# Decay factors of a lane's next chunk made between levels 2 and 3 of the chunk's inverse, with the mask added in place

**Trace summary.** The page is one execution under the profiler, slowest core; times in us unless marked ns, Lnnn a source line. Parts: engine busy times, 40 slices in busy tenths (PEclk is TensorE's granted clock), DMA queues, the critical chain, the costliest instruction groups (busy, mean ns, idle before and its releaser), DMA issues.

```text
span 2191.5 us, 37069 instructions; the slowest of 8 cores (2156.7 to 2191.5 us)
## 1 busy us (share of the span) xinstructions
PE 1818.2 (83%) x12592; PEld 1094.6 (50%) x12592; DVE 1092.2 (50%) x1864; ACT 816.3 (37%) x1759; POOL 279.6 (13%) x265
## 2 busy tenths in 40 slices
PE   3668857788877878775697799999999999999995
PEld 2445544555555556553243455555464646464552
DVE  4657767776677544553155233333333242423258
ACT  3667856777887644432144100101010101010122
POOL 1011111112232322221000000000000000000000
PEclk9889977999999978886898899999999999999998
DMA  9333461343333353324754567757675757575937
GB/s 205 36 58 58 88 140 37 45 55 55 49 49 49 64 83 69 78 39 62 153 188 95 101 111 99 142 66 128 78 135 69 118 84 121 88 103 93 140 89 257
DMA packets 237852, 206.87 MB, mean 94 GB/s; under 512 B 7251, under 2 KB 222547, under 8 KB 231141
## 3 DMA queue, kind: packets, MB, share of 16 engines
q0 software_dynamic: 168544, 105.45, 37.8%
q1 hardware_dynamic: 69128, 99.05, 15.2%
HBM read 283.49 MB, written 27.75 MB: 142 GB/s over the span
## 4 chain that ended last, share of the span: by engine, by line
PE 57%; DVE 12%; issue 10%; DMA 10%; ACT 9%; POOL 1%; DVEq 0%; ACTq 0%; SPq 0%; POOLq 0%; another core or an unknown queue 0%
PE pb L692 19%; PE pb L705 18%; PE pb L663 8%; PE pb L746 3%; DMA wbuf<-w_up 3%; DVE arena L1015 2%; DMA hT<-w_out 2%; DMA arena<-xall 2%; DVE arena L1305 2%; PE pb L889 1%; DVE arena L1058 1%; PE pb L893 1%; ACT arena L1547 1%; ACT arena L1504 1%; PE pb L837 1%
## 5 line engine op out<-in xcount | busy, mean ns | idle before, releaser
L663 PE MATMUL pb<-hT,wbuf 128*128 128x388 bf16 (+6 forms) x2688 | 538.3, 334 | 6.4 <-DVE hT L1077 4.9
L692 PE MATMUL pb<-arena,wbuf 128*128 128x347 bf16 (+1 forms) x3072 | 461.6, 314 | 28.6 <-DMA wbuf<-w_up 26.4
L705 PE MATMUL pb<-wbuf,arena 128*128 128x512 bf16 x1920 | 420.5, 379 | 9.6 <-DVE arena L1331 9.6
L692 PEld LDWEIGHTS pb<-arena,wbuf 128*128 128x128 bf16 x3072 | 301.9, 99 | 188.1 <-issue 32.5
L1635 ACT ACTIVATE arena<-pb 128x347 bf16<-128x347 f32 (+1 forms) x192 | 88.4, 461 | 807.2 <-PE pb L692 807.2
L663 PEld LDWEIGHTS pb<-hT,wbuf 128*128 128x128 bf16 x2688 | 258.3, 104 | 115.3 <-issue 36.6
L705 PEld LDWEIGHTS pb<-wbuf,arena 128*128 128x128 bf16 x1920 | 185.6, 98 | 240.8 <-issue 20.8
L1331 DVE TENSOR_TENSOR arena<-arena 128x347 bf16<-128x347 bf16 (+1 forms) x192 | 65.4, 342 | 354.0 <-ACT arena L1635 353.5
L1015 DVE SCALAR_TENSOR_TENSOR arena<-pb,pvec_sb,arena 128x384 f32<-128x384 f32 (+1 forms) x360 | 202.3, 567 | 9.7 <-ACT arena L1422 1.5
L1305 DVE SCALAR_TENSOR_TENSOR arena<-arena,pb 128x512 bf16<-128x512 bf16 x192 | 129.9, 681 | 74.0 <-PE pb L893 73.4
L1593 ACT ACTIVATE arena<-pb 128x512 bf16<-128x512 f32 x192 | 113.1, 591 | 106.7 <-PE pb L889 105.9
(11 more groups left out here) (253 smaller groups left out, 2088.1 us busy)
## 6 DMA issues: line engine op xcount, KB each, us to landing
wbuf<-w_up POOLq DMA_DIRECT2D x32, 1024.0 KB, 12.7
wbuf<-w_down POOLq DMA_DIRECT2D x30, 1024.0 KB, 9.1
wbuf<-w_in POOLq DMA_DIRECT2D x28, 1024.0 KB, 10.6
arena<-xall SPq DMA_DIRECT2D x24, 1024.0 KB, 8.9
arena<-gcd SPq DMA_DIRECT2D x32, 256.0 KB, 4.2
arena<-st_gdn SPq DMA_DIRECT2D x16, 512.0 KB, 4.1
y_mid<-arena SPq DMA_DIRECT2D x8, 1024.0 KB, 4.7
arena<-st_gdn SPq DMA_DIRECT2D x32, 256.0 KB, 7.3
```

The costliest lines, as they stand in the source:

```text
L663: ins = e.matmul(out=pb[b["ph"]][:, 0:n], lhsT=wbuf[s["unit"] % NW][:, kc * 256 + s["j"] * 128:kc * 256 + (s["j"] + 1) * 128], rhs=hT[:, k ...
L692: ins = e.matmul(out=pb[b["ph"]][:, 0:s["n"]], lhsT=wbuf[s["unit"] % NW][:, kc * 256 + s["j"] * 128:kc * 256 + (s["j"] + 1) * 128], rhs=hT ...
L705: ins = e.matmul(out=pb[b["ph"]][0:r, 0:n], lhsT=src[:, kc, s["t"] * 128:s["t"] * 128 + r], rhs=w[:, kc * n:(kc + 1) * n], start=(kc == 0) ...
```

**Old kernel.**

| what | value |
|---|---|
| time, median of 3 runs | 2203.18 us (2194.8 to 2393.53) |
| profiled execution, its own time | 2193.13 us |
| its span on the slowest core (core 1) | 2191.5 us |
| spans of the 8 cores | 2156.7 to 2191.5 us |
| mean granted TensorE clock, by core | 0.924 to 0.930 |
| busy: TensorE (PE), VectorE (DVE), ScalarE (ACT), GpSimd (POOL) | 1818.2, 1092.2, 816.3, 279.6 us |
| TensorE busy in 620 to 680 us | 47.69 of 60 us |
| TensorE busy in 740 to 800 us | 44.16 of 60 us |

**Reference program.**

```python
gc = jnp.cumsum(g, axis=-1)
decay = jnp.exp(jnp.where(tril, gc[..., :, None] - gc[..., None, :], -jnp.inf))
kb = k * beta[..., None]
lmat = jnp.where(strict, jnp.einsum('bhncd,bhnsd->bhncs', kb, k) * decay, 0.0)
a_mat = lmat + jnp.eye(CHUNK, dtype=jnp.float32)
rhs = jnp.concatenate([v * beta[..., None], kb * jnp.exp(gc)[..., None]], axis=-1)
sol = lax.linalg.triangular_solve(a_mat, rhs, left_side=True, lower=True)
u, w = sol[..., :DV], sol[..., DV:]
intra = jnp.where(tril, jnp.einsum('bhncd,bhnsd->bhncs', q, k) * decay, 0.0)

def step(s, inp):
    qi, ki, ui, wi, gci, ai = inp
    v_new = ui - jnp.einsum('bhcd,bhde->bhce', wi, s)
    o = jnp.einsum('bhcd,bhde->bhce', qi * jnp.exp(gci)[..., None], s) + jnp.einsum('bhcs,bhse->bhce', ai, v_new)
    g_last = gci[..., -1]
    s = s * jnp.exp(g_last)[..., None, None] + jnp.einsum(
        'bhcd,bhce->bhde', ki * jnp.exp(g_last[..., None] - gci)[..., None], v_new)
    return s, o
```

**Patch.**

`Em` is dropped: the mask is added into `Ep` itself, and `IL` and `Wb` get memory of their own. The items `gk` (the products kg and qg on GpSimd), `gD`, `gQ` and `gf` of a chunk, which stood behind level 5, now stand ahead of level 3. The waits and the tables that count the signals follow: the mask add waits for `Eb` of the same chunk instead of level 5 of the lane's previous chunk, and the load of `Ep` waits for `DTB` of the lane's previous chunk.

```diff
--- before.py
+++ after.py
@@ -40,11 +40,12 @@
 
 
 LEV = range(6)
-PE_A = ["K", "I"] + [x + str(l) for l in LEV for x in "WZ"] + ["D"]
-PE_B = PE_A + ["Q"]
+WZ = lambda *levels: [x + str(l) for l in levels for x in "WZ"]
+PE_A = ["K", "I"] + WZ(0, 1, 2) + ["D"] + WZ(3, 4, 5)
+PE_B = ["K", "I"] + WZ(0, 1, 2) + ["D", "Q"] + WZ(3, 4, 5)
 AC = ["IL"] + ["W%d" % l for l in LEV]
-DV_A = ["A"] + ["Z%d" % l for l in LEV] + ["kd"]
-DV_B = ["A"] + ["Z%d" % l for l in LEV] + ["kd", "intra"]
+DV_A = ["A", "Z0", "Z1", "Z2", "kd", "Z3", "Z4", "Z5"]
+DV_B = ["A", "Z0", "Z1", "Z2", "kd", "intra", "Z3", "Z4", "Z5"]
 OG_A = ["kg"]
 OG_B = ["kg", "qg"]
 FA = ["E", "DTB"]
@@ -233,13 +234,15 @@
         n1 = [("gK", n) + bank(gd, V_(n, "A")), ("gI", n) + bank(ga, A_(n, "IL"))]
         n2 = []
         for l in LEV:
+            if l == 3:
+
+                n2 += [("gk", n), ("gD", n) + bank(gd, V_(n, "kd"))]
+                if main:
+                    n2.append(("gQ", n) + bank(gd, V_(n, "intra")))
+                if n + 2 < 32:
+                    n2.append(("gf", n + 2))
             (n1 if l < 3 else n2).append(("gW", n) + bank(ga, A_(n, "W%d" % l)) + (l,))
             (n1 if l < 3 else n2).append(("gZ", n) + bank(gd, V_(n, "Z%d" % l)) + (l,))
-        n2 += [("gk", n), ("gD", n) + bank(gd, V_(n, "kd"))]
-        if main:
-            n2.append(("gQ", n) + bank(gd, V_(n, "intra")))
-        if n + 2 < 32:
-            n2.append(("gf", n + 2))
         return n1, n2
 
     def chain(self, n):
@@ -489,15 +492,13 @@
         h4 = lambda ap: ap.rearrange("p (h i) -> p h i", h=4)
         KT, VT, QT = ([h4(a1b(4096)) for _ in H2] for _ in range(3))
         wpl = arena1b[:, 2 * 8192:2 * 9216].rearrange("p (g c n) -> p g c n", g=4, c=2)
-        Ep, Em, IL, Wb = [], [], [], []
+        Ep, IL, Wb = [], [], []
         Eb, DTB, DTBs, At, kg, qg, kd, intra = ([] for _ in range(8))
         Yt = [a1b(512) for _ in range(4)]
         for lane in H2:
             Ep.append(a1f(512))
-            o = off[0]
-            Em.append(a1f(512))
-            IL.append(arena1b[:, 2 * o:2 * o + 512])
-            Wb.append(arena1b[:, 2 * o + 512:2 * o + 1024])
+            IL.append(a1b(512))
+            Wb.append(a1b(512))
             for lst in (Eb, DTB, DTBs, At, kg, qg, kd, intra):
                 lst.append(a1b(512))
         Xb, yb, osq, qsq = (a1b(512) for _ in range(4))
@@ -1544,7 +1545,7 @@
                     if n >= 2:
                         e.wait_ge(gd[l], V_(n - 2, "intra", "A"))
                     for h in range(4):
-                        ins = e.activation(out=DTB[l][:, h * 128:(h + 1) * 128], in_=Em[l][:, h * 128:(h + 1) * 128], func=AF.Exp,
+                        ins = e.activation(out=DTB[l][:, h * 128:(h + 1) * 128], in_=Ep[l][:, h * 128:(h + 1) * 128], func=AF.Exp,
                                            bias=bia[part][:, ws(n) + h:ws(n) + h + 1])
                     ins.then_inc(fa[l], 1)
                 elif k == "sB":
@@ -1749,9 +1750,8 @@
                     n = it[1]
                     part, g, c, l = where(n)
                     e.wait_ge(ge[l], 16 * (n // 2 + 1))
-                    if n >= 2:
-                        e.wait_ge(gp[l], P_(n - 2, "Z5"))
-                    e.tensor_tensor(out=h4(Em[l]), in0=h4(Ep[l]), in1=bc4((negi if part else negs)[:]), op=ALU.add).then_inc(fo[l], 1)
+                    e.wait_ge(fa[l], FA_(n, "E"))
+                    e.tensor_tensor(out=h4(Ep[l]), in0=h4(Ep[l]), in1=bc4((negi if part else negs)[:]), op=ALU.add).then_inc(fo[l], 1)
                     if part:
                         e.wait_ge(fa[l], FA_(n, "DTB"))
                         if n >= 18:
@@ -1841,8 +1841,7 @@
                     part, g, c, l = where(n)
                     e.wait_ge(gc_d, 16 * (part + 1))
                     if n >= 2:
-                        e.wait_ge(fa[l], FA_(n - 2, "E"))
-                        e.wait_ge(fo[l], FO_(n - 2, "Em"))
+                        e.wait_ge(fa[l], FA_(n - 2, "DTB"))
                     src = gcd[part].ap()[ws(n):ws(n) + 4, :].rearrange("h t -> (h t)").unsqueeze(0).to_broadcast([128, 512])
                     e.dma_start(out=Ep[l], in_=src).then_inc(ge[l], 16)
 
```

**Forecast.** The prediction took TensorE, in fixed order and the longest engine from roughly 250 to 1000 us, to bound the kernel: 2203 - 21 - 6 + 5, about 2180 us, range 2150 to 2208.

**After the run.** The edit cost 2.1% of the run time.

| | kernel before | changed kernel |
|---|---|---|
| time, median (lowest to highest) | 2226.03 us (2194.8 to 2393.53, 4 runs) | 2245.87 us (2243.36 to 2321.11, 4 runs) |
| ratio to the kernel before, 95% interval | | 1.0209 [1.016, 1.0259] |
| profiled execution, its own time | 2193.13 us | 2246.5 us |
| its span, slowest core | 2191.5 us (core 1) | 2244.8 us (core 2) |
| chunks 0 to 15 | 407.9 us | 454.4 us |

The kernel is slower by 2.1% (interval 1.6 to 2.6%). The ratio leaves out runs that a slower state of a die disturbed, so it isn't the quotient of the medians. The last two lines are read from the traces: from the first K product (the first product of a chunk) of chunk 0 (at 106.6 and 108.3 us) to that of chunk 16 (514.5 and 562.7), and from there to the last product that updates the state (1013.6 and 1059.7).

What follows compares the result with a forecast made beforehand.

Steps and rivals of the forecast that it cites:

- That the wait for A would go: At the seam between two chunks: nearly all of TensorE's 21.7 us wait for A goes; 21 us taken off.
- That level 3 would wait less for level 2: Two products now between levels 2 and 3: 5 to 8 of the 46.8 us wait for the subtraction go.
- That the mask add would be free of its old wait, with nothing added: At the chunk seam: mask add (1.48 us) needn't wait for level 5 of the lane's previous chunk; no instruction added.
- That projections between the items would give slack, at a price of 5 us: In the middle of the inverse: ScalarE copies level 3 some 6 us after A; mostly slack, charged 5 us.
- The rival: ScalarE's block stops TensorE at level 3 in every chunk: 2.5 us net over 30 chunks, about 2250 us; chance 0.07.

**Why the prediction was wrong.**

**The main cause.** With the mask added in place, GpSimd's mask add must wait until ScalarE has made the first exponential from the same buffer. ScalarE works in order, meets the four masked exponentials next, and stands until the mask is there: it is idle 51.7 us ahead of them over the chunk work, 49.1 us of it for the mask, where it was 12.1. Adding just that wait to the kernel before, with nothing moved, made it slower by 1.56% (ratio 1.0156, interval 1.0104 to 1.0209); giving the changed kernel a buffer of its own for the masked sums took it from 1.0209 to 0.9912 of the time before; the same wait put into that kernel brought it back to 1.0145. In the middle of the inverse, what lies behind the stand in ScalarE's order is the copy of level 3's W, so TensorE's Z products waited 113.7 us for ScalarE's copies, 18.4 before.

**That the wait for A would go.** The prediction said that nearly all of TensorE's 21.7 us at the seam of two chunks would go. Right: 1.6 us stayed.

**That level 3 would wait less for level 2.** The prediction took 5 to 8 us for that. The W products' wait for VectorE's subtraction fell more, from 54.6 to 12.9 us, but 19.8 us came back as a wait of the W products of the second half for VectorE's product with the decays (Q), which now stands straight ahead of them.

**That the mask add would be free of its old wait, with nothing added.** The prediction noted that the mask add would no longer wait for level 5, and that no instruction was added. It passed over the wait that came instead, on the first exponential, which stands in the diff. Before, the mask add could run ahead of the first exponential: in one step it began at 390.18 us, the first exponential at 392.04 and the masked ones at 392.56, with no idle time between. After, the seven steps between 250 and 460 us have 1.50 to 2.04 us of idle time there. The prediction did have ScalarE wait for the mask add, as a part of some 6 us per chunk that it held to be mostly slack; that each of the two engines now waits for the other, which made 39.6 us more of standing in 32 chunks, it did not see.

**That projections between the items would give slack, at a price of 5 us.** This is the step that made the forecast wrong: ScalarE's block in the middle of the inverse was charged 5 us, and TensorE's Z products waited 95.3 us more for ScalarE's copies (113.7 against 18.4). The prediction took the average length of a chunk, 25 us, for the distance between two neighbouring items. But W and Z of level 3 have next to nothing between them: a small transpose of 0.35 us at one step, four projection matmuls of 0.82 us at another. In the first of these W is at 404.49 and Z at 409.44, 4.28 us of it waiting. Of the Z products' waits, 84.4 us fall in the first half and 29.3 in the second. In the second the same few projection matmuls lie between, but W of level 3 itself comes later, behind the Q product and its wait for VectorE, so that less of ScalarE's block is left when W is done. The prediction also read its waits from 250 us on and took the chunk work to begin there; it begins at 107 us, and seven of the first sixteen chunks had begun by 250.

**The rival.** The one sentence on the other side, that ScalarE's block would stop TensorE at level 3 and give about 2250 us, names the place and comes near the time that was measured (2246). Its reason was only half of it: it counted GpSimd's products kg and qg into the block, and the first exponential waited for those only 6.7 us in all. What held ScalarE up beyond its own work was the mask add between its two exponentials, which could be taken away and put back. That the number fits is in part luck: the rival had 2.5 us in every one of 30 chunks, where Z of level 3 waited 3.34 to 9.69 us in chunks 0 to 15 and at most 2.67 in chunks 16 to 29.

**What the moved order itself is worth.** With the own buffer, so without the stand, the new order makes the kernel faster by 0.9% (0.9912, 0.9893 to 0.9931), and with the four exponentials put behind level 3, mask still in place, by 1.6% (0.9841, 0.9806 to 0.9875). The forecast of 1% thus fits the order alone in its number, but not in its terms: with the own buffer the Z products still waited 72.7 us for ScalarE's copies, 18.4 before; the exponentials themselves still stand ahead of the copy there. In that trace the first half is 17.6 us longer than in the kernel before and the second 20.9 us shorter, so what the order gains it gains in the second half (the traces are single executions: their sums differ by 3 us, where the ratio makes it some 19). In the changed kernel the second half, where the wait for A lay, came out even (499.1 and 497.0 us), and the first half lost 46.5 us.

The Trainium skill says in "PSUM — Partial Sum Buffer", section "Engine vs sequencer instructions", that the queues of ScalarE, VectorE and GpSimd are strict FIFO. The traces agree: a copy whose product had started on TensorE at 404.49 us and took 0.39 us ran at 408.62, behind 1.50 us in which ScalarE did nothing.

Part of the 46.5 us is TensorE itself: in the first half it was busy 314.31 us for the same products, 299.14 before, at a mean granted clock of 0.83 instead of 0.89. At one step the four W products took 0.39 us at a granted clock of 1.00, and the four Z products of the same shape 0.59 us at 0.50, the lower level of 1.2 GHz; the clock had fallen while TensorE stood for 4.28 us between them. In both pairs of kernels that differ by the added wait alone, the mean clock of the first half was lower with it, in one trace each: 0.84 against 0.89 for the kernel before, 0.83 against 0.86 for the changed kernel with the own buffer. How much of the loss the clock makes was not tried by itself.

**What to carry to other kernels.**

Writing a result over its input saves memory and takes away one wait, but it puts the writer behind every other reader of that input; if such a reader and the consumer of the result sit next to each other on an in-order engine, that engine stands for as long as the step between takes. Before moving a step that passes between engines, look at which item comes next on each engine and when somebody needs it, at several places of the trace, not at the average spacing. If the engine must wait for its partner, put the next unrelated item between its two halves: that alone turned 2.1% slower into 1.6% faster here.

**What the runs showed of the hardware that was not expected.**

In the kernel before, about 38 us more of standing on ScalarE (12.1 to 50.6 us) cost 1.56%, about 34 us of 2207: nearly one for one, though ScalarE bounds nothing by its busy time (37% of the whole span, some 70% of the first half of the chunk work). In the new order with the own buffer the same wait added the same 38 us of standing (13.1 to 51.3) and cost 2.3 points (0.9912 to 1.0145), about 51 us: more than the standing itself. In the first half of those two traces TensorE was also busy longer for the same products, 316.54 against 303.50 us, at a mean granted clock of 0.83 against 0.86; that this makes the difference is not shown.
